# Peer-layer entries: eight query slabs by rows, norm by halves, tile 0 first

## The edit

In each peer layer the first eight query slabs become row slabs: slab c holds the weights of chunk c of x for 1024 query features, and its product for a tile needs only that chunk. Slabs 0, 1, 2 are multiplied by tile 0 first and then by tile 1; the norm goes by halves, and its order on VectorE and ScalarE is (tile 0, half 0), (1, 0), (0, 1), (1, 1). The result lies by tokens and is turned by 16 transposes; the other eight query slabs stay by columns. The scores of the first quads are taken later. The norm ahead of peer2 (`skewed_rms`) follows the same order.

```diff
@@ constants and the order of the slabs
-SCORES_AFTER = (5, 9, 13, 16)
+SCORES_AFTER = (12, 14, 15, 16)
+TURN_AFTER = (9, 11)
+SKEW = ((0, 0), (1, 0), (0, 1), (1, 1))
...
-          ("wq0", HP, "col"), ("u0", KEYS, "col"), ("v0", KEYS, "row"),
+          ("qw0", DC, "wide"), ("wq0", HP - DC, "col"), ("u0", KEYS, "col"), ("v0", KEYS, "row"),
...
@@ Tensor
-    def wide(self, s, c, banks, at=0):
+    def wide(self, s, c, banks, at=0, tiles=range(NT)):
...
-        for t in range(NT):
+        for t in tiles:
...
-        ins.then_inc(k.used, 1)
+        if NT - 1 in tiles:
+            ins.then_inc(k.used, 1)
...
+    def skewed_queries(self, layer, src):
+        k, pe, w = self.k, self.pe, self.w
+        first, parts, banks = k.first[f"qw{layer}"], k.parts_before(f"peer{layer}"), k.query_banks()
+        def turn(n):
+            t, half = SKEW[n]
+            pe.wait_ge(k.h_part, parts - 4 + n + 1)
+            for c in range(4):
+                ins = pe.transpose(k.acc[t * 2 + half][:, c * P:(c + 1) * P],
+                                   src[t][:, (4 * half + c) * P:(4 * half + c + 1) * P], k.ident[:, :])
+            ins.then_inc(k.xt, 1)
+        def slabs(*chunks, tiles=range(NT)):
+            for c in chunks:
+                self.wide(Slab(first + c), c, banks, tiles=tiles)
+        self.keep_busy(20)
+        turn(0)
+        self.keep_busy(12)
+        w.next(k.x_ready)
+        slabs(0, 1, tiles=[0])
+        turn(1)
+        slabs(2, tiles=[0])
+        w.next(k.x_ready)
+        slabs(0, 1, 2, tiles=[1])
+        turn(2)
+        turn(3)
+        slabs(3)
+        w.next(k.x_ready, 2)
+        slabs(4, 5, 6, 7)
...
@@ Tensor.peer
+        def turned(pair):
+            if pair:
+                w.next(k.q_copied, 2)
+            else:
+                w.next(k.q_tok, 4)
+            for n, bank in enumerate(k.turn_banks()):
+                for j in range(2):
+                    hp = 4 * pair + 2 * n + j
+                    for t in range(NT):
+                        ins = pe.transpose(bank[:, j * T + t * P:j * T + (t + 1) * P],
+                                           q_tok[:, t, hp * P:(hp + 1) * P], k.ident[:, :])
+                ins.then_inc(k.q_turned, 1)
...
-        for n in range(HP):
-            self.features(Slab(first + n), fresh=n == 0)
+        for n in range(DC, HP):
+            self.features(Slab(first + n), bank=k.query_bank(n))
+            if n in TURN_AFTER:
+                turned(TURN_AFTER.index(n))
...
@@ Scalar.finish, ahead of peer2 (a peer layer after "s")
-            for t in range(NT):
-                self.tile_squares(t)
+            self.tile_squares(0)
             if after:
-                self.lead_x([0])
                 self.split_lead(Slab(end + 1))
-                self.lead_x([1])
                 self.split_lead(Slab(end + 2))
+                self.lead_x([0], halves=[0])
+            self.tile_squares(1)
+            if after:
+                for t, half in SKEW[1:]:
+                    self.lead_x([t], halves=[half])
...
@@ Scalar.finish, ahead of peer0 and peer1
+        if after in (("peer0",), ("peer1",)):
+            self.centred_squares(0)
+            self.tile_std(0, eps)
+            self.split_lead(Slab(end + 1))
+            self.split_lead(Slab(end + 2))
+            self.lead_x([0], halves=[0])
+            self.centred_squares(1)
+            self.tile_std(1, eps)
+            for t, half in SKEW[1:]:
+                self.lead_x([t], halves=[half])
...
@@ Scalar.peer
-        for n in range(HP):
-            self.column(Slab(first + n), q[:, n, :])
+        self.leads(first, DC)
+        self.wide(first + DC - 1, [(k.query_banks()[t * 2 + half], q_tok[:, t, half * 512:(half + 1) * 512], ACT.Copy)
+                                   for t in range(NT) for half in range(2)], k.q_tok)
+        for n in range(DC, HP):
+            query(n)
+            if n in TURN_AFTER:
+                turned(TURN_AFTER.index(n))
...
@@ Vector, ahead of peer0 and peer1 (skewed_layer_norm)
+        residual(0, 0)
+        residual(0, 1)
+        minus_mean(0)
+        residual(1, 0)
...
+        centre(0, 0)
+        variance(0)
+        self.inverse_std(0)
+        scale(0, 0)
+        residual(1, 1)
+        minus_mean(1)
+        self.rest_part(0, before)
+        centre(1, 0)
+        variance(1)
+        self.inverse_std(1)
+        scale(1, 0)
+        centre(0, 1)
+        self.rest_part(1, before)
+        scale(0, 1)
+        centre(1, 1)
+        scale(1, 1)
+        self.rest_part(2, before)
+        self.rest_part(3, before)
...
@@ the weights on the host
-        d[f"wq{n}"] = columns(wq)
+        d[f"qw{n}"] = wq[:, :D].reshape(DC, P, D)
+        d[f"wq{n}"] = columns(wq[:, D:])
```

More of the change, by code:

```diff
@@ L74 @@
 STREAM = [("ab_in", 8, "col"), ("ab_wide", 8, "wide"), ("ab_out", 8, "row"),
-          ("wq0", HP, "col"), ("u0", KEYS, "col"), ("v0", KEYS, "row"),
+          ("qw0", DC, "wide"), ("wq0", HP - DC, "col"), ("u0", KEYS, "col"), ("v0", KEYS, "row"),
           ("c_in", 16, "col"), ("c_wide", 8, "wide"), ("c_gate", 8, "col"), ("c_out", 8, "row"),
-          ("wq1", HP, "col"), ("u1", KEYS, "col"), ("v1", KEYS, "row"),
+          ("qw1", DC, "wide"), ("wq1", HP - DC, "col"), ("u1", KEYS, "col"), ("v1", KEYS, "row"),
           ("s_in", 21, "col"), ("s_gate", 12, "wide"), ("s_conv", 12, "col"), ("s_out", 16, "row"),
-          ("wq2", HP, "col"), ("u2", KEYS, "col"), ("v2", KEYS, "row")]
+          ("qw2", DC, "wide"), ("wq2", HP - DC, "col"), ("u2", KEYS, "col"), ("v2", KEYS, "row")]
 PARTS_OF = {"ab": ("in", "wide", "out"), "c": ("in", "wide", "gate", "out"), "s": ("in", "gate", "conv", "out")}
 RMS_AFTER = ("s", "peer2")
-BUSY = {"ab": (0, 0, 12), "peer0": (0, 0, 0), "c": (0, 0, 0), "peer1": (0, 0, 0), "s": (0, 0, 0), "peer2": (12, 6, 6)}
+BUSY = {"ab": (0, 0, 12), "c": (0, 0, 0), "s": (0, 0, 0)}
 STAGES = ("ab", "peer0", "c", "peer1", "s", "peer2")
 STAGE_OF = {f"{x}_{part}": x for x in ("ab", "c", "s") for part in ("in", "wide", "gate", "conv", "out")} | {
-    f"{x}{n}": f"peer{n}" for x in ("wq", "u", "v") for n in range(3)}
+    f"{x}{n}": f"peer{n}" for x in ("qw", "wq", "u", "v") for n in range(3)}
 class Slab:
@@ L232, in __init__ @@
         self.meta = sem("meta_loaded")
+        self.q_tok = sem("query_by_token")
+        self.q_turned = sem("query_transposed")
+        self.q_copied = sem("query_copied")
         self.s_full = sem("scores_full")
@@ L292, in peers_to, with query_banks, turn_banks, query_bank @@
         return sum(name[:4] == "peer" for name in self.stages[:self.stages.index(f"peer{layer}") + 1])
+    def query_banks(self):
+        return [*self.col, self.misc]
+    def turn_banks(self):
+        return [self.misc, self.acc[3]]
+    def query_bank(self, n):
+        return self.acc[n - DC] if n < DC + SLOTS else None
     def gate_pass(self, layer, late):
@@ L329 @@
 CAND = QT
+QTOK = MIX
 PICK = CAND + 2048
@@ L445, in peer, with queries @@
         layer = int(k.stages[n][4])
-        wq, at = f"wq{layer}", SLOTS + 1
         quarters = [(t, half) for t in range(NT) for half in range(2)]
-        stream(wq, SLOTS if n == 0 else 0, at)
-        if n:
-            sp.wait_ge(k.h_part, k.parts_before(f"peer{layer}"))
+        def queries(at, to):
+            for i in range(at, to):
+                name = f"qw{layer}" if i < DC else f"wq{layer}"
+                put(name, Slab(k.first[f"qw{layer}"] + i), i % DC)
+        at = 2 * SLOTS
+        queries(0, at)
+        sp.wait_ge(k.h_part, k.parts_before(f"peer{layer}"))
         keys = view(k.big, KEYT, HP, KEYS)
@@ L455, in peer @@
             sp.dma_start(keys[:, cut, :], k.d["keys"][layer][:, cut, :]).then_inc(k.keys, 16)
-            stream(wq, at, at + 3)
+            queries(at, min(at + 3, HP))
             at += 3
@@ L491, in sync_program @@
     sp.dma_start(view(k.big, JUNK, P), k.d["iota"]).then_inc(k.iota, 16)
-    head = "wq" + k.stages[0][4] if k.stages[0][:4] == "peer" else f"{k.stages[0]}_in"
+    head = f"{k.stages[0]}_in"
     for n in range(SLOTS):
@@ L502, in slab_between @@
             opened += 1
-    if k.stages[0][:4] != "peer":
-        params(k.stages[0], slab_between)
+    params(k.stages[0], slab_between)
     for n, stage in enumerate(k.stages):
@@ L546, in peer @@
     def peer(layer):
-        stage(f"wq{layer}", HP)
+        stage(f"qw{layer}", HP)
         u = f"u{layer}"
@@ L667, in transpose_x @@
         self.keep_busy(busy[NT])
+    def skewed_queries(self, layer, src):
[25 more added lines that the diff above has]
+        slabs(4, 5, 6, 7)
     def peer(self, layer):
         k, pe, w = self.k, self.pe, self.w
-        first = k.first[f"wq{layer}"]
+        first = k.first[f"qw{layer}"]
         q = view(k.big, QT, HP, T)
+        q_tok = view(k.big, QTOK, NT, D)
         keys = view(k.big, KEYT, HP, KEYS)
+        def turned(pair):
[10 more added lines that the diff above has]
+                ins.then_inc(k.q_turned, 1)
```

(122 more changed lines are left out.)

## What the kernel has to compute

```python
def peer_ffn(n, w_q, sub_keys, expert_u, expert_v):
    q = (t @ w_q.astype(n.dtype)).reshape(T, PEER_HEADS, 2, PEER_HALF_2)
    s = jnp.einsum('thsd,hskd->thsk', q, sub_keys.astype(n.dtype)).astype(jnp.float32)
    v_half, i_half = lax.top_k(s, PEER_TOPK)
    ...
    act = jax.nn.gelu(jnp.einsum('td,tkd->tk', xb, u), approximate=False) * gb
    return jnp.einsum('tk,tkd->td', act, expert_v[eb].astype(xb.dtype))
...
h = layer_norm(DN_ALPHA * h + mix.astype(h.dtype), ln_g[layer, 0], ln_b[layer, 0])
ffn = peer(h, peer_w_q[layer], peer_sub_keys[layer], peer_u[layer], peer_v[layer])
...
h = h + peer_ffn(rmsnorm(h, g_ffn[l]), w_q[l], sub_keys[l], expert_u[l], expert_v[l])
```

## The kernel as it stood

| what | value |
|---|---|
| median of three runs | 2906.75 us (2904.91 to 2908.68) |
| profiled execution, span | 2904.1 us |
| PE busy | 2869.2 us, 99% |
| DVE, ACT, POOL busy | 1934.1, 1562.2, 894.8 us |
| chain that ended last, share of PE | 90% |
| weight copy w_hi (ACT L829), mean of one | 1056 ns, x941 |
| weight rest w_lo (POOL L527), mean of one | 2515 ns, x357 |

### One profiled run, no edit

The page is one execution under the profiler, slowest core; times in us unless marked ns, Lnnn a source line. Parts: engine busy times, 40 slices in busy tenths (PEclk is TensorE's granted clock), DMA queues, the critical chain, the costliest instruction groups (busy, mean ns, idle before and its releaser), DMA issues.

```text
span 2904.1 us, 59734 instructions
## 1 busy us (share of the span) xinstructions
PE 2869.2 (99%) x21539; PEld 2620.1 (90%) x21539; DVE 1934.1 (67%) x3382; ACT 1562.2 (54%) x2548; POOL 894.8 (31%) x361
## 2 busy tenths in 40 slices
PE   8999999999999999999999999999999999999999
PEld 7899999888888889999998888889899999988887
DVE  4388577787556536947778855675539667788655
ACT  4444444677455554444467745554544544577554
POOL 3689600000004368970000000265779910000000
PEclk9999999999999999999999999999999999999999
DMA  6566655555765556665555576433565665555664
GB/s 214 163 184 184 185 168 172 173 176 174 240 192 158 151 160 182 184 185 170 170 174 174 175 238 192 151 128 127 164 192 181 182 181 167 173 175 176 207 193 161
DMA packets 146464, 515.20 MB, mean 177 GB/s; under 512 B 17552, under 2 KB 18576, under 8 KB 146336
## 3 DMA queue, kind: packets, MB, share of 16 engines
q1 hardware_dynamic: 146336, 513.46, 56.9%
HBM read 509.20 MB, written 4.19 MB: 177 GB/s over the span
## 4 chain that ended last, share of the span: by engine, by line
PE 90%; DVE 3%; ACT 2%; POOL 2%; issue 2%; DMA 1%; SPq 0%; DVEq 0%; ACTq 0%; POOLq 0%
PE col L576 15%; PE col L578 15%; PE col L577 15%; PE acc L576 13%; PE acc L578 13%; PE acc L577 13%; POOL w_lo L527 2%; PE col L723 2%; PE acc L723 2%; PE acc L683 1%; ACT w_hi L829 1%; ACT work L889 0%; PE acc L2301 0%; PE misc L2314 0%; DVE acc L1105 0%
## 5 line engine op out<-in xcount | busy, mean ns | idle before, releaser
L527 POOL TENSOR_TENSOR w_lo<-ring,w_hi 128x1024 fp32r<-128x1024 f32 x357 | 894.6, 2515 | 1442.5 <-ACT w_hi L829 1441.8
L829 ACT ACTIVATE w_hi<-ring 128x1024 fp32r<-128x1024 f32 x941 | 993.6, 1056 | 533.3 <-PE acc L578 439.3
L576 PE MATMUL col<-x_hi,w_hi 128*128 128x256 f32 (+1 forms) x3976 | 1125.0, 283 | 5.1 <-DVE x_lo L1089 3.6
L577 PE MATMUL col<-x_lo,w_hi 128*128 128x256 f32 (+1 forms) x3976 | 1118.9, 281 | 0.0
L578 PE MATMUL col<-x_hi,w_lo 128*128 128x256 f32 (+1 forms) x3976 | 1118.4, 281 | 0.0
L527 DVE TENSOR_TENSOR w_lo<-ring,w_hi 128x1024 fp32r<-128x1024 f32 x584 | 714.2, 1223 | 379.0 <-ACT w_hi L829 375.6
L576 PEld LDWEIGHTS col<-x_hi,w_hi 128*128 128x128 f32 x3976 | 750.7, 189 | 9.4 <-issue 6.2
L578 PEld LDWEIGHTS col<-x_hi,w_lo 128*128 128x128 f32 x3976 | 751.7, 189 | 0.0
L577 PEld LDWEIGHTS col<-x_lo,w_hi 128*128 128x128 f32 x3976 | 747.5, 188 | 0.7
L576 PE MATMUL acc<-w_hi,c_hi 128*128 128x512 f32 x1664 | 653.5, 393 | 1.0 <-issue 1.0
L578 PE MATMUL acc<-w_hi,c_lo 128*128 128x512 f32 x1664 | 648.3, 390 | 0.0
(11 more groups left out here) (303 smaller groups left out, 1870.3 us busy)
## 6 DMA issues: line engine op xcount, KB each, us to landing
ring<-in_u SPq DMA_DIRECT2D x384, 512.0 KB, 3.7
ring<-in_v SPq DMA_DIRECT2D x384, 512.0 KB, 3.6
ring<-in_wq SPq DMA_DIRECT2D x48, 512.0 KB, 3.7
ring<-in_s_in SPq DMA_DIRECT2D x21, 512.0 KB, 3.4
ring<-in_c_in SPq DMA_DIRECT2D x16, 512.0 KB, 3.7
ring<-in_s_out SPq DMA_DIRECT2D x16, 512.0 KB, 3.3
ring<-in_s_gate SPq DMA_DIRECT2D x12, 512.0 KB, 3.3
ring<-in_s_conv SPq DMA_DIRECT2D x12, 512.0 KB, 3.2
```

The lines of the kernel that those rows point to most:

```text
L527: eng.tensor_tensor(k.w_lo[s.slot][:, :], k.ring[s.slot][:, :], k.w_hi[s.slot][:, :].bitcast(F32), ALU.subtract).then_inc(k.lo[s.slot], 1)
L576: pe.matmul(out, a[0], b[0], start=start, stop=False, **kw)
L577: pe.matmul(out, a[0], b[1], start=False, stop=False, **kw)
L829: act.activation(k.w_hi[s.slot][:, :], k.ring[s.slot][:, :], ACT.Copy).then_inc(k.hi[s.slot], 1)
```

## On the chip

The edit cost 0.52% of the run time.

| | before | after |
|---|---|---|
| median | 2907.65 us (4 runs, 2904.91 to 2908.68) | 2922.68 us (4 runs, 2920.97 to 2925.6) |
| profiled execution, span | 2904.1 us | 2922.2 us |
| ratio after / before | | 1.0052, 95% interval 1.004 to 1.0065 |

What follows compares the result with a forecast made beforehand. The prediction took TensorE, busy for 99% of the span, to bound the kernel. Its terms, -9.7 + 18.3 + 4.3, summed to +12.9 us, giving 2919.5 us, between 2911 and 2930.

Steps and rivals of the forecast that it cites:

- queries start earlier, sum of three: At the three entries to a peer layer, first query matmuls start 4.0 us earlier, 1.7 at the third: 9.7 us gained.
- from first query matmul to slab 3, before: In each joint before the change, slab 3 started 8.5 us after the start S of the queries.
- the same, after: In each joint after the change, slab 3 starts at S + 14.6 us, S being the start of the queries.
- idle before slab 3: TensorE idles some 4.2 us a joint, as slab 3 needs an x_hi copy, a weight copy and GpSimd's subtraction.
- 16 transposes a layer that turn the row slabs' result: Turning the token-major queries adds 2.4 us a layer on TensorE, by the pace of eight transposes in 1.31 us.
- row slabs stream faster, given back by eight a layer: In each peer layer, row slabs stream about 0.12 us faster each, 1.0 us back for eight.
- lower clock behind the stop: If the idle stretches lower TensorE's clock, the kernel takes some microseconds more; not in the sum.
- its largest term: Slab 3 starts 6.1 us later in each joint, 18.3 us lost in all.
- The strongest way to the other side: Slab 3's weight parts are ready in time, transposes hide between slabs: about 2902 us; no chance of its own given.

## Looking back

### Why the prediction was right, and what in its sum was not

The kernel became 15.0 us slower, 2922.7 against 2907.7 us, and the forecast was 12.8 us slower. The main cause of the measured loss is a weight copy that stands too late in ScalarE's program. After the change ScalarE copies the weights of the fourth query slab (slab 3) only behind the last two x_hi copies, and those need transposes that TensorE makes after three slabs by both tiles. TensorE stood 4.11 us idle at slab 3 in each of the three peer layers, and worked at 1.2 GHz for a while behind it. With that one copy moved ahead of the two x_hi copies the kernel took 2911.2 us, and with slab 4's moved too 2905.4 us, against 2922.7 us with the change as it is and about 2908 us before. ScalarE ran its list in the order written. The Trainium skill says so too, in "PSUM — Partial Sum Buffer", section "Engine vs sequencer instructions": the queues of ScalarE, VectorE and GpSimd are strict FIFO. The trace agrees: at the first entry TensorE was done with slab 0, and so its slot free, from 104.5; ScalarE sat idle for 5.71 us until 107.82, behind the transposes begun at 107.18, with the copy of slab 3 behind two x_hi copies in its list. It made that copy at 108.79.

Point by point, per joint (the stretch between a mixer and its peer layer, three in all) unless said otherwise:

| step of the forecast | forecast | measured in the two traces |
|---|---|---|
| queries start earlier, sum of three | 9.7 us | 10.6 us (8.81, 8.83, 6.18 us behind the joint's first filler matmul before; 4.51, 4.52, 4.21 after) |
| from first query matmul to slab 3, before | 8.5 us | 8.56 us |
| the same, after | 14.6 us | 14.35, 14.34, 14.84 us |
| idle before slab 3 | about 4.2 us | 4.11 us, three times |
| 16 transposes a layer that turn the row slabs' result | 2.4 us | 1.58 us |
| row slabs stream faster, given back by eight a layer | 1.0 us | about 0.4 us (2.79 us a slab in the first layer, 2.84 before) |
| lower clock behind the stop | "some microseconds more", not in the sum | slab 3 took 5.28, 4.45, 4.45 us instead of 2.87: 5.6 us in the profiled execution; 3.7 us by time |

The mechanism was the right one and its largest term was met: the forecast lost 18.3 us at slab 3 and gained 9.7 us at the start; the traces have 17.9 and 10.6. That left about 7 us. The other terms were missed. The turning was mis-sized: the forecast took its pace from eight transposes that last 1.31 us from first start to last end before the change. That is too long for two reasons: the second four of them waited for VectorE's next piece of the norm (their row of weight loads is below; the first four begin at 98.45), and the span holds the latency of the last one. Eight in a row after the change last 1.03 us. By the forecast's own pace, 1.31 us for eight, sixteen would even be 2.6 us and not the 2.4 that the sum has, which would have made it 13.5 us instead of 12.9.

```profile
99.10 0.42 PEld L664 LDWEIGHTS acc<-ident,h_tok 128*128 128x128 f32 x4 [0.24 <-DVE h_tok L1146]
```

What counts in a busy queue is how much later the next matmul starts:

```profile
134.43 0.60 PE L740 MATMUL misc<-ident,work 128*128 128x128 f32 x4
134.87 0.60 PE L740 MATMUL acc<-ident,work 128*128 128x128 f32 x4
135.22 0.36 PE L598 MATMUL acc<-x_hi,w_hi 128*128 128x256 f32 x1
```

Eight transposes, two rows, hold up the next slab by 135.22 - 134.43 = 0.79 us, so sixteen cost 1.58. The row slabs were mis-sized too, 0.05 us faster each and not 0.12, so that turning and row slabs together cost 3.5 us where the sum has 4.3. And the low clock was named but put at nothing in the sum. It fell to 0.50 within the 4.11 us of idling or just behind them in each joint; before the change no wait of TensorE at a joint was longer than 1.04 us, and no slow slab stood behind one. With 34 small filler matmuls over the stop slab 3 took 2.87 us and the kernel 3.7 us less, 2919.2 against 2922.9 us. So the two misses have opposite signs, and the nearness of 12.8 to 15.0 us owes a little to that: by the traces the turning and the row slabs came out 0.8 us under the sum, the low clock 5.6 us over it. The Trainium skill, "TensorE: Matmul & The Clock Gate", section "What's actually happening", says that the default state is throttled and activity releases the throttle; its section "Wait — 56ns, not 53.3ns?" has 426.7 ns from start to start of matmuls of 512 columns while cold. The trace agrees with both: the clock falls with the idling and comes back under work, and the matmuls of slab 3 start 427 ns apart. By the same section they are 215.7 ns apart when warm. Here, where each matmul has its own weights to load, it was about 230 ns, and the measured pace is the one that holds for this kernel.

The strongest way to the other side that the forecast gave, with slab 3's parts ready in time and about 2902 us, is about what the kernel became once both copies were early: 2905.4 us.

What stays open. Taking tile 0 first is worth its price only with the early copies. With both tiles together, no stop and no early start, the kernel took 2916.6 us, 8.7 us over before. In its profile the three layers were 10.7 us over; the turning is 4.7 us of that, transposes of x that stand between the slabs 2.4 us, later starts (3.4 us of it at the last peer layer, where the new norm order feeds TensorE later) 3.7 us, less 1.2 for the faster row slabs, and 1.1 us is left over. And a kernel with the column slabs of before under the new norm order wasn't tried.

### What to carry to other kernels

When work for a later stage is given an early start, walk every engine's program to the first thing that its slot, copy or semaphore lets go, not only to the first matmul: here a copy that had been free to run since its slot was empty stood behind two others that waited for TensorE itself. A gain of 4.3 us at the head of a stage was lost three slabs later, and moving that one copy ahead gave back more than 11 us in all. Price an idle stretch of TensorE with the slow work behind it, and price short work in a busy queue by the delay of the next start, not by its latency.

### What the runs showed of the hardware

One idle stretch of 4.1 us between two busy ones was enough to put the granted clock to 0.50, in six joints of six that were profiled with that stop and without fillers. In the kernel with slab 3's copy alone moved ahead, whose stop is 1.24 us, slab 4 ran at its usual pace in three joints of three (2.8 us). Between the two nothing is certain: an idle stretch of 2.44 us in the last mixer was followed by a granted clock of 0.51 after the change, and one of 2.69 us at the same place before it by 1.00. How long it stayed low differed: slab 3 took 5.28 us once and 4.43 to 4.45 us five times. 34 small filler matmuls over the stop kept slab 3 at 2.87 to 2.88 us in all six joints profiled with them. Row and column form of the same slab cost TensorE nearly the same, 2.79 us for twelve matmuls of 512 columns and 2.84 us for twenty-four of 256.
